# Five pieces of the sample tokens' attention to a prompt tile instead of four, and the up weights loaded six tiles sooner

**Trace summary.** One profiled execution on the slowest core, in us unless ns is written; L12 is line 12 of the kernel. 1 busy time (PEld: TensorE's weight loads), 2 busy tenths in 40 slices (PEclk: granted clock), 3 DMA queues, 4 the chain that ended last, 5 costly groups with the idle time before them and its releaser, 6 DMA issues.

```text
span 2805.2 us, 46334 instructions; the slowest of 8 cores (2745.4 to 2805.2 us)
## 1 busy us (share of the span) xinstructions
PE 2300.7 (82%) x15601; PEld 1185.7 (42%) x15601; DVE 1657.4 (59%) x3568; ACT 1470.2 (52%) x3259; POOL 673.6 (24%) x1165
## 2 busy tenths in 40 slices
PE   0698887668888548899999998889899899999678
PEld 0255555445555314434434344354345344342442
DVE  0466667744345445567787888235567777888400
ACT  0276665544466444446657675444356566676420
POOL 1044433264423302213203021122022022020210
PEclk9699999989799858999999999999999999999899
DMA  9267611142211643443452523444633623415054
GB/s 162 53 116 127 123 52 51 38 85 67 79 46 52 127 107 108 143 146 115 129 147 66 178 69 108 138 129 143 174 119 98 194 90 107 136 60 145 30 166 124
DMA packets 201145, 304.73 MB, mean 109 GB/s; under 512 B 69944, under 2 KB 92480, under 8 KB 199384
## 3 DMA queue, kind: packets, MB, share of 16 engines
q1 hardware_dynamic: 184968, 259.13, 31.3%
q0 software_dynamic: 15952, 42.66, 9.3%
HBM read 279.69 MB, written 64.66 MB: 123 GB/s over the span
## 4 chain that ended last, share of the span: by engine, by line
PE 53%; DVE 16%; ACT 9%; DMA 8%; issue 6%; another core or an unknown queue 4%; SPq 2%; POOL 1%; DVEq 0%; ACTq 0%; POOLq 0%
PE ps L1128 14%; PE ps L1112 14%; DMA wdr<-wds_d 5%; PE ps L887 3%; DVE maskb L1652 3%; PE ps L1079 3%; PE ps L1070 2%; PE ps L1006 2%; PE ps L1092 2%; PE ps L991 2%; PE ps L1018 2%; PE ps L1081 2%; DVE Eb L1671 1%; DMA w_d<-wall 1%
## 5 line engine op out<-in xcount | busy, mean ns | idle before, releaser
L734 POOL TENSOR_TENSOR uT<-r 128x256 bf16<-128x256 f32 (+1 forms) x512 | 321.7, 630 | 1384.5 <-ACT r L1368 1383.2
L1128 PE MATMUL ps<-wdr,uT 128*128 128x512 bf16 x2048 | 529.8, 393 | 65.2 <-DMA wdr<-wds_d 59.1
L1652 DVE TENSOR_SCALAR_CACHE_REDUCE maskb<-scores,sb 128x384 bf16<-128x384 f32 (+13 forms) x364 | 537.1, 1476 | 6.6
L1112 PE MATMUL ps<-h2T,wu 128*128 128x256 bf16 (+1 forms) x4096 | 506.5, 274 | 39.1 <-DVE xr L1684 24.4
L1112 PEld LDWEIGHTS ps<-h2T,wu 128*128 128x128 bf16 x4096 | 375.0, 98 | 157.9 <-issue 113.8
L1335 ACT ACTIVATE rl<-ps 128x512 bf16<-128x512 f32 (+3 forms) x640 | 303.3, 534 | 256.8 <-PE ps L1006 256.0
L887 PE MATMUL ps<-wi,hT 128*128 128x512 bf16 (+1 forms) x1536 | 364.2, 384 | 70.0 <-DVE hT L1559 39.3
L1357 ACT ACTIVATE Eb<-ps 128x512 bf16<-128x512 f32 x544 | 295.1, 600 | 145.3 <-PE ps L1071 144.9
L1128 PEld LDWEIGHTS ps<-wdr,uT 128*128 128x128 bf16 x2048 | 172.8, 99 | 327.1 <-issue 184.9
L1368 ACT ACTIVATE r<-ps 128x256 f32<-128x256 f32 (+1 forms) x512 | 197.9, 388 | 215.7 <-PE ps L1112 213.1
L1671 DVE TENSOR_TENSOR Eb<-Eb,maskT 128x512 bf16<-128x512 bf16 x544 | 219.7, 445 | 55.1 <-ACT Eb L1357 50.0
(11 more groups left out here) (292 smaller groups left out, 3402.2 us busy)
## 6 DMA issues: line engine op xcount, KB each, us to landing
wdr<-wds_d SPq DMA_DIRECT2D x512, 256.0 KB, 3.7
xa<-xp SPq DMA_DIRECT2D x32, 512.0 KB
xb<-xp SPq DMA_DIRECT2D x32, 512.0 KB, 5.7
yp<-xb SPq DMA_DIRECT2D x32, 512.0 KB, 3.0
xr<-yp SPq DMA_DIRECT2D x64, 256.0 KB, 5.0
yp<-xr SPq DMA_DIRECT2D x64, 256.0 KB, 3.6
pk_d<-pk SPq DMA_DIRECT2D x32, 480.0 KB
pkb<-pk_d SPq DMA_DIRECT2D x32, 384.0 KB, 4.7
```

Source lines behind the costliest of these rows:

```text
L734: e.tensor_tensor(out=uT[:, hc, 0:w], in0=r2[hc % 4][:, 0:w], in1=r2[hc % 4][:, 0:w], op=ALU.mult)._wait_ge(aU.sem, aU.at(q, f"u{hc}")).th ...
L1112: i = e.matmul(PS[M[hc % 2]][:, 0:w], lhsT=wu[:, c, hc * 128:(hc + 1) * 128], rhs=h2T[:, c, 0:w], start=(c == 0), stop=(c == 7))
L1128: j = e.matmul(PS[M[a]][:], lhsT=uT[:, hc, a * 128:(a + 1) * 128], rhs=wdr[n % 5][:, i, :], start=(hc == 0), stop=(hc == 31))
L1652: e.tensor_scalar(out=maskb[:, 0:L], in0=s[:, 0:L], scalar1=mid1, scalar2=None, op0=ALU.is_ge, op1=ALU.add, accum_out=cnt)._wait_ge(dB.sem ...
```

**Starting point.**

- time, median of 3 runs: 2800.49 us (2793.5 to 3001.23)
- profiled execution: 2806.73 us, span 2805.2 us
- spans of the 8 cores: 2745.4 to 2805.2 us
- granted TensorE clock, mean by core: 0.933 to 0.945
- TensorE matmul, VectorE, ScalarE, GpSimd busy: 82%, 59%, 52%, 24%
- chain that ended last: PE 53%, DVE 16%, ACT 9%, DMA 8%
- `wu` loads: issue to landing, min / median / max: 10.2 / 31.8 / 53.0 us
- first matmul on `wu`: at 1064.3 us

**Computes.**

```python
def trunk_layer(x, s0, lb, attend, ...):
    h = rms_norm(x, norm1_g)
    aq, ak, av, iq, ik, iw, rq, rf, ri, rg = split(h @ w_in)
    att = attend(aq, ak, av, iq, ik, iw)        # indexer scores -> top 256 keys -> softmax attention
    rec, S_new = hgrn2_mixer(rq, rf, ri, rg, ...)   # gated linear recurrence
    x = x + concat([att, rec]) @ w_out
    h2 = rms_norm(x, norm2_g)
    return x + square(relu(h2 @ w_up)) @ w_down

def sample_attention(...):                      # attend, for the sample tokens
    scores = indexer_scores(iq, iw, concat(cache_kidx[page_table], ik))
    idx = top_k(scores, 256)
    return softmax_attend(aq, gather(cache_k, idx), gather(cache_v, idx))
```

**Change tried.** A tile takes five pieces instead of four: TensorE takes the fifth behind the indexer queries' projection and ahead of the next tile's input transposes, ScalarE, VectorE and GpSimd behind the last operation of the tile. The 115 pieces lie in tiles 1 to 23, and the load of `wu` is issued at tile 25 instead of 31.

```diff
         def slot(chunk):
-            return 1 + chunk // 4
+            return 1 + chunk // 5
         WU_TILE = slot(CHUNKS - 1) + 2
...
 # pool_rec
                 e.tensor_copy(out=kd[:, 192:256], in_=kikf[:, 128:192]).then_inc(gG.sem, gG.one(t, "kd1"))
+            advance(satt, 1)
...
 # pe_first
                     i.then_inc(pJ.sem, pJ.one(t, "IQ"))
+                    advance(cuts, 1)
                     if t < LAST:
                         pe_x(e, t + 1)
...
 # act_first
                                  func=AF.Copy)._wait_ge(pJ.sem, pJ.at(t, "IQ")).then_inc(aP.sem, aP.one(t, "iqT"))
+                advance(cuts, 1)
...
 # dve_first
                                     in1=bc(sm[:, 11:19], 2, [128, 8, 64]), op=ALU.mult).then_inc(dP.sem, dP.one(t, "qn"))
+                advance(cuts, 1)
```

**Forecast.** The prediction took the first stage as no engine's bound but a chain of short steps over the engines. Pieces +38, border store -27 and weights' traffic +12 gave +23 us: 2822 us, in 2778 to 2860.

**Effect.** The edit cost 3.0% of the run time.

The changed kernel takes 2884.18 us (median of 4 runs, 2868.0 to 2939.32) against 2796.99 us for the kernel before beside it. The ratio is 1.0305, with a 95% interval of 1.025 to 1.0361: slower, where a time within 2% was forecast. One of its four runs, 2939.32 us, had one die at a lower granted clock and is not in the ratio.

What follows compares the result with a forecast made beforehand.

Steps and rivals of the forecast that it cites:

- TensorE's next projection waits for a copy behind the old tile's last operation: First stage, tile boundary: the next tile's first piece waits for the fifth's copy on VectorE, projection about 4 us later.
- The pieces cost 84 - 46 = 38 us: First stage: a fifth piece delays some 20 tiles by 4.2 us each; six tiles without pieces save 7.7 us each.
- The early weights cost 12 us in the tiles beside them: Tiles 25 to 27: the up weights coming in slow input loads and small stores, an estimated 12 us back.
- The store at the border gives 27 us back: Stages' border: with the up weights long loaded, the `w_d` store takes some 3 us instead of 30.2, 27 us off.
- The sum of +23 us: Whole kernel: 38 - 27 + 12 = +23 us, so no change within 2%.
- The strongest way to the other side, 2870 us: Bisecting pieces (two VectorE counting passes before the next projection) and weights' traffic cost twice as much; slower by over 2%: 0.13.

**Why the prediction was wrong.**

The main cause, shown: the fifth piece lies at a tile's end, and the next tile's first piece, which must wait for it, stands ahead of that tile's first gate projection, so each tile starts late. With that first piece put behind the projection, and all else of the change kept, the ratio to the kernel before fell from 1.0305 to 1.0112. With only four pieces a tile, but the fourth at the change's fifth place, it rose to 1.0487. By the first stage, on the mean of the cores, the order is worth 62 of the 83 us that the pieces cost: with it moved (and GpSimd's fifth piece beside its third) the stage took 835.1 us instead of 896.8.

- *TensorE's next projection waits for a copy behind the old tile's last operation.* Right, and it is what the trace shows: 4.93 us idle in front of the first piece of a scoring tile, and a projection that starts 6.1 us after the input's operation instead of 1.4. The Trainium skill, PSUM — Partial Sum Buffer, section "Engine vs sequencer instructions", says that matmuls start in program order; the trace agrees, for the projection's input was there at 341.0 us and it started at 345.85.
- *The pieces cost 84 - 46 = 38 us: 4.2 us of delay in each of 20 tiles, less 7.7 us for each of six tiles that lose their pieces.* This is the step that failed, by its size. On the mean of the cores the stage grew by 114.8 us (782.0 to 896.8). Some 32 of that lie in the four tiles around the load of the weights (106.2 - 4 x 18.5), so the pieces cost 83 us net where 38 were put. One price stood for all kinds of pieces. By the forecast's prices the scoring tiles (11 before, 9 after) would cost 22 us more and the tiles on gathered rows (7 before, 6 after) 17.5 us more; they cost 37 and 44.5 us more. A fifth piece cost a scoring tile 4.9 us and a row tile 9.3, while a scoring tile that was saved gave back only 3.8 us (22.3 over the bare 18.5). Two things in the traces had no term. The projection after the wait ran at half clock, 3.2 us or more instead of 1.9. And in a tile that works on gathered rows the chain runs over ScalarE as well: there the projection started 7.5 us after the input's operation, in the scoring tile 6.1, where it was 1.4 before. (The 4.2 us has no working: its two rows, the end of the copy at 290.7 us and the projection's start at 287.5, lie 3.2 us apart, and by the trace after the change the waiting piece adds 1.2. The 7.7 us also counts tile 0, which has no pieces; over tiles 1 to 29 of that core it is 7.9.)
- *The early weights cost 12 us in the tiles beside them.* Too low, the second term that was off: 32 us, with one input load of 31.0 and one packed store of 26.3 us in the chain. With the weights loaded at tile 31 these four tiles took 74.6 us on one core instead of 105.7.
- *The store at the border gives 27 us back.* Right: 30.2 to 3.0 us. So load and border cancel; with the weights back at tile 31 the ratio was 1.0292, the change's own within its interval.
- *The sum of +23 us.* With the measured terms it is 83 + 32 - 32 (from the last input to the first up matmul, on the slowest cores) = +83, against 87.2 measured. (The forecast's 2822 us is 1.5 us less than 2800.49 + 23.)
- *The strongest way to the other side, 2870 us.* The direction was rightly named and given too small a chance. That its time is near the measured 2884 is luck: of its two grounds the weights came true (32 us where 12 were put) but cancel against the border, and the bisecting pieces did not carry it. In a bisecting tile the projection does come late (`hT` at 427.90, projection at 434.89 us), but the mostly bisecting tiles cost 83 us over the bare tile after the change and 82 before. With the order moved (and GpSimd's fifth piece beside the third) the mostly bisecting tiles 10 to 15 fell only from 194.0 to 185.0 us, the scoring tiles from 244.7 to 214.2, the row tiles from 233.3 to 211.6.

Open: with the order moved, pieces still cost some 21 us more than before (835.1 - 31 x 18.5 - 32 = 230 against 782.0 - 31 x 18.5 = 209). The row tiles cost 23 us more, the scoring tiles 6 more, the mostly bisecting ones 8 less. In the row tiles the granted clock was 0.82 on cores 0 and 4, where it was 0.88 and 0.93 before, and ScalarE waits for a GpSimd clamp that stands behind gathers (26.3 us in these tiles on core 5). Moving GpSimd's fifth piece beside its third took neither away (ratio 1.0127), so these two were not told apart.

**What to carry to other kernels.**

Side work cut into pieces that hand over between engines is paid at its hand-overs: ahead of each slot, ask where the piece before it ends on the other engine, and what main work stands behind the waiting piece in the same queue. A slot behind the last operation of one engine, followed by a slot ahead of the first operation of another, joins two tiles that overlapped until then. Count the delay for each kind of piece, and add what TensorE loses at the lower clock behind the wait.

**What the runs showed of the hardware.**

A wait of some 5 us in front of a projection also slowed the projection behind it. With the fourth of four pieces moved to the tile's end TensorE idled 4.93 us, and the projection started 5.4 us after the input's operation instead of 1.4. Behind the wait its eight matmuls of 512 columns took 3.62 us, at the level of 1.2 GHz, where without it they took 1.89, at that of 2.4 GHz. The later start and the slower projection, 4.1 and 1.7 us, make up nearly all that a scoring tile lost (tiles 10 and 11: 26.9 us instead of 21.0, mean of the cores). The granted clock of the scoring stretch on core 0 was 0.98 before, 0.87 with the wait, 0.98 with the order moved. The Trainium skill, TensorE: Matmul & The Clock Gate, Part 1, says that the array's clock is halved when it has been idle; the trace agrees, with the two durations just given.

A load of 16 MB issued by GpSimd stretched single transfers beside it to 26 to 31 us, wherever it was put: the `w_d` store before (30.2 us, and 3.0 with the load moved away), an input load and a packed store after (31.0 and 26.3 us, in tiles that took 40.3 and 26.4 us instead of 18.5).
